# One shorter first load, narrow last gate blocks and row-wise stores in a conditioned decoder step

## The chip, the cores and the metric

The kernel runs on all 8 cores of one Trainium2 chip. Each core takes 128 of the 1024 prompt positions and one of the eight sample rows; nothing passes between the cores, and each core reads the whole of the weights for itself. The metric is the time on the device in microseconds of the slowest core; lower is better.

## The reference

One layer of a trunk with two groups of inputs, a prompt (1024 positions) and eight samples, which share the weights. D is 1024, all numbers are fp32.

```python
mod = silu(c) @ w_ada + b_ada                      # six parts of 1024 columns
sh1, sc1, g1, sh2, sc2, g2 = split(mod, 6)
h = rmsnorm(x, norm1_g) * (1 + sc1) + sh1
y, new_pool, new_sconv, new_conf = mixer(h, ...)   # pooling, short convolution, Conformer
x = x + g1 * y
h = rmsnorm(x, norm2_g) * (1 + sc2) + sh2
x = x + g2 * (square(relu(h @ w_ff1)) @ w_ff2)
y = rmsnorm(x, final_g)
```

The change is about the first loads, about g2 (the "gate" below) in the last two lines, and about storing y. The mixer's pooling divides a running sum by the count of positions in its window, which differs from the window's width only at the first positions of the sequence, and multiplies each group of 64 channels by its own 64x64 matrix.

## The kernel before

**Loads.** SP issues all of them on one queue: a table of small parameters (`pack`, line 419, 998 words a partition), the inputs (`x`, line 420, 8 x 159 words a partition), then 70 loads of weights into 11 slots of 1 MB (line 427). A slot is filled again when its readers are done (the waits at line 401 and those beside it). The last of the 70 hold the gate's weights: blocks 0, 1 and 2 with 1 MB each, then the two halves of block 3 with 0.5 MB each. POOL clears some tiles (lines 440 to 443), issues eight loads of single rows that hold the gate's bias and the final gain (`qrows`, line 448), and unpacks parts of the table.

**Start.** ScalarE waits for the table and computes a sigmoid (line 500), waits for x and squares it (line 503). TensorE, kept busy by dummy products (line 919), sums the squares over the channels (line 966) and then takes the first blocks of modulation weights as they land (line 929). POOL computes the pooling from line 469 to 488; its result is used at line 1050.

**Middle.** TensorE goes through the input projection, the mixer, the output projection and the MLP in an order written out by hand. In the MLP, ff1 tiles (line 979) alternate with ff2 tiles (line 1122); the ff2 weights are split by ScalarE (line 608) and VectorE (line 842) into two parts, and VectorE adds up the sample's part (line 850).

**Tail.** g2 is computed in four blocks of 256 columns. The products of a block (`gate_units`, line 1136) sum over 1024 rows in two halves of 512; in each half four products run side by side in the four quadrants of the array, so the block leaves four partial sums in four groups of 32 rows. VectorE adds the bias, which lies in row 0 and row 31 of each group (`add_gate_rows`, line 863). A product with a selecting matrix then sums the groups and spreads the prompt's row over all 128 partitions (`spread_gate`, line 1147); a second one does so for the sample's row, in one quadrant for each block (line 1171). VectorE multiplies the MLP's result by the spread gate and adds x (`gate_block`, lines 879 and 881); ScalarE squares each finished block with a running sum (line 627). TensorE's order is: block 1, spreads 0 and 1, block 2, the sample's column sums (line 1163), spread 2, block 3, spread 3, four sample spreads. VectorE's order is: the bias addition of block 1, blocks 0 and 1, the bias addition of block 2, first half times the final gain (line 888), block 2, the bias addition of block 3, the sum of three squares (line 892), block 3, then the sample's product and sum (lines 899 and 901), reciprocal, second half of y (line 906), and the sample's output row (line 912). ScalarE takes the last root (line 642), squares the sample (line 645), takes its root (line 648), and scales the first half of y (line 652).

**Stores.** y is stored in two column halves of 512: the second by SP (line 432), the first by ScalarE (line 655). SP then stores the sample's output, four rows of 256 words taken from every 32nd partition (line 434), and waits for all (lines 435 and 436). `new_out`, the new states, is stored by SP behind the last weight load (line 430).

Of the kernel before, what the change touches and what calls it, by code (L numbers as in the profile page):

```python
# [19 lines left out]
PBUF, SK, CK = 15, 3, 31  # L20
HALO = CK - 1
# [35 lines left out]
MODS_COL = 320  # L57

# [45 lines left out]
GATE_BLOCKS = 4  # L104
QROW_N = (GATE_BLOCKS + 1) * QCOLS
GATE_UNITS = [("gate", j, part) for j in range(GATE_BLOCKS) for part in range(2)]
# [77 lines left out]
for _name, _n in (("c", KD * 2), ("b_ada", 6 * KD), ("norm1", KD), ("norm2", KD), ("pscale", POOL_C),  # L184
                  ("sconv_w", SK * CONV_C), ("conf_w", CK * CONV_C), ("conf_b", CONV_C), ("ln_g", CONV_C),
                  ("ln_b", CONV_C), ("mask", 1), ("rcount", POOL_C * POOL_OUT), ("st_pool", POOL_C * PBUF),
                  ("st_sconv", CONV_C * (SK - 1)), ("st_conf", CONV_C * HALO), ("pool_w", POOL_C * P), ("ident", P), ("sel", 2),
                  ("selq", QUADS)):
    PACK[_name] = (PACK_N, PACK_N + _n)
    PACK_N += _n  # L190

# [8 lines left out]
def build_program():  # L200
# [5 lines left out]
    x_in = dram_in("x_in", [P, KD, COLS])  # L206
    pack_in = dram_in("pack_in", [P, PACK_N])
# [3 lines left out]
    ys_out = nc.dram_tensor("ys_out", [QUADS, QCOLS], F32, kind="ExternalOutput").ap()  # L211
# [10 lines left out]
    with es:  # L222
# [6 lines left out]
        x = sb("x", [P, KD, COLS])  # L229
# [3 lines left out]
        pack = sb("pack", [P, PACK_N])  # L233
        qrows = sb("qrows", [P, QROW_N])
        ones = sb("ones", [P, P])
        spread = sb("spread", [P, QUADS, P])
# [6 lines left out]
        gate_rows = sb("gate_rows", [P, GATE_BLOCKS, QCOLS])  # L243
# [55 lines left out]
        pool_w = packed("pool_w").rearrange("p (c n) -> p c n", c=POOL_C)  # L299
        ident = packed("ident")  # L300

        gate_bias = qrows[:, 0:GATE_BLOCKS * QCOLS].rearrange("p (j n) -> p j n", j=GATE_BLOCKS)
        final_rows = qrows[:, GATE_BLOCKS * QCOLS:QROW_N]

# [16 lines left out]
        GATE_BANKS = (3, 4, 0, 1)  # L321
# [4 lines left out]
        pack_loaded = sem("pack_loaded")  # L326
        x_loaded = sem("x_loaded")
# [4 lines left out]
        states_placed = sem("states_placed")  # L332
        csig_ready = sem("csig_ready")
# [36 lines left out]
        gate_rows_ready = sem("gate_rows_ready")  # L370
        gate_spread = sem("gate_spread")
# [15 lines left out]
        y_stored = sem("y_stored")  # L387
        first_half_stored = sem("first_half_stored")
# [22 lines left out]

        def in_width(n):
            return COLS - FIRST_COL[IN_TILES[n][0]]
# [25 lines left out]
        def _(gp):  # L439
            nc.gpsimd.memset(qrows[:], 0.0).then_inc(cleared, 1)  # L440
            nc.gpsimd.memset(ones[:], 1.0)
            nc.gpsimd.memset(eps[:], EPS)
            nc.gpsimd.memset(cact[:], 0.0).then_inc(cleared, 1)  # L443
            gp.wait_ge(cleared, 1)
# [5 lines left out]
            gp.wait_ge(pack_loaded, 16)  # L450
# [32 lines left out]
            for g in range(len(WINDOWS)):  # L483
                c, rows = g // 2, slice(g % 2 * P // 2, (g % 2 + 1) * P // 2)
                done = step(nc.gpsimd.tensor_mul(pool_d[rows, c, :], sums[g][rows, c, PBUF:POOL_EXT],
                                                 rcount[rows, c, :]))
# [11 lines left out]
        def _(act):  # L498
            act.wait_ge(pack_loaded, 16)
            nc.scalar.activation(csig[:], c_in, ACT.Sigmoid).then_inc(csig_ready, 1)  # L500
            act.wait_ge(x_loaded, 16)
            act.wait_ge(cleared, 2)
            nc.scalar.activation(sq[:], x[:], ACT.Square).then_inc(squares_ready, 1)
# [16 lines left out]
            nc.scalar.activation(preload[:], eps[:], ACT.Sigmoid)  # L520
            for b in range(KD):
# [102 lines left out]
            def square_block(j):  # L624
                act.wait_ge(x2_ready, j + 1)
# [16 lines left out]
            nc.scalar.activation(tail[:, 1:2], ssq[:, GATE_BLOCKS - 1:GATE_BLOCKS], ACT.Sqrt, bias=tail[:, 0:1],  # L642
                                 scale=1.0 / D).then_inc(last_root, 1)
# [11 lines left out]
            act.dma_start(y_out[:, 0:D // 2], y_sb[:, 0:D // 2]).then_inc(first_half_stored, 16)  # L655
            act.wait_ge(first_half_stored, 16)

        @block.vector
        def _(v):
# [7 lines left out]
            def inverse_root(count, n):  # L667
# [4 lines left out]
            v.wait_ge(cleared, 2)  # L672
            nc.vector.tensor_mul(cact[:, :, PROMPT_ROW:PROMPT_ROW + 1], c_in[:, :, 0:1], csig[:, :, 0:1])
            nc.vector.tensor_mul(cact[:, :, SAMPLE_ROW:SAMPLE_ROW + 1], c_in[:, :, 1:2], csig[:, :, 1:2]
                                 ).then_inc(cact_ready, 1)
            step(nc.vector.scalar_tensor_tensor(gain1_bias[:], b_ada[:, SC1 * KD:(SC1 + 1) * KD], 1.0, packed("norm1"),
# [3 lines left out]
            scaled = step(nc.vector.tensor_mul(xn[:], x[:], rstd[:].unsqueeze(1).broadcast_to([P, KD, COLS])))  # L680
# [179 lines left out]
            def add_gate_rows(j):  # L860
                v.wait_ge(ada_used, MOD_AT[("gate", j, 1)] + 1)
# [416 lines left out]
```

## Time and profile before

| what | us |
|---|---|
| median of 2 runs | 241.68 (241.45 to 241.9) |
| the profiled execution, its own time | 242.56 |
| its span, slowest core (core 0) | 240.7 |
| spans of the 8 cores | 237.0 to 240.7 |
| products of gate block 1 start (core 0) | 224.90 |
| sample's store issued (core 0) | 237.01 |

The span goes from the first to the last instruction of a core; the time holds what lies around it as well. The profile names each instruction by engine, line and operand. A number in brackets behind an instruction is the idle time of its engine before it, with what ended that.

### The profile page before, as it was taken

The page shows a single profiled execution, that of the slowest core. Times are in us where ns is not written, and L with a number is a line of the kernel's source. Part 1 is how long each engine was busy: PE and PEld are TensorE (multiplying, and loading weights), DVE is VectorE, ACT ScalarE, POOL GpSimd, SP SyncE. Part 2 cuts the span into 40 slices and gives each one's busy share as a digit, 9 for nine tenths or more (in the row PEclk, how much of TensorE's full clock was granted, in tenths as well). Part 3 has the DMA queues.
Part 4 walks back from the last instruction along what each step waited for, and adds up shares of the span by engine and source line. Part 5 has one row for each costly group of instructions (what it writes and reads, how often), then busy time and mean ns, then how long its engine had stood idle before and what let it go on. Part 6 is the DMA issues. An engine that isn't in the chain of part 4 may idle for free.

```text
span 240.7 us, 5386 instructions; the slowest of 8 cores (237.0 to 240.7 us)
## 1 busy us (share of the span) xinstructions
PE 215.8 (90%) x1770; PEld 186.9 (78%) x1770; DVE 145.4 (60%) x300; ACT 95.4 (40%) x223; POOL 15.1 (6%) x38
## 2 busy tenths in 40 slices
PE   5779976999989999999999898999999999997950
PEld 5656756999989689965889797998999888884510
DVE  0043333399996243230477687788888878788772
ACT  2283530121001272230265553556655555664141
POOL 8400000002702000000000000000000000000000
PEclk9999997999999999999999999999999999999995
DMA  7899999999999999999999999999999999999302
GB/s 188 258 318 329 334 334 319 328 331 346 321 331 343 321 336 321 349 344 319 336 330 336 321 331 334 340 336 329 330 349 330 336 328 330 350 317 336 138 7 89
DMA packets 11090, 74.03 MB, mean 308 GB/s; under 512 B 1460, under 2 KB 1592, under 8 KB 2488
## 3 DMA queue, kind: packets, MB, share of 16 engines
q1 hardware_dynamic: 10664, 73.39, 91.6%
q8 instruction: 15, 0.25, 0.5%
q10 hardware_dynamic: 144, 0.26, 0.3%
q14 instruction: 11, 0.09, 0.2%
q0 software_dynamic: 256, 0.04, 0.2%
HBM read 73.03 MB, written 0.66 MB: 306 GB/s over the span
## 4 chain that ended last, share of the span: by engine, by line
PE 45%; DMA 41%; DVE 5%; issue 3%; SPq 2%; ACT 2%; DVEq 0%; ACTq 0%
DMA raw<-w_stream 41%; PE banks L979 28%; PE banks L1122 7%; PE banks L951 4%; SPq L427 2%; DVE dc L743 2%; PE banks L1001 1%; PE banks L1042 1%; PE banks L1147 1%; PE banks L966 1%; PE banks L1081 1%; DVE xn L879 1%; DVE xn L881 1%; DVE acc_s L850 1%; PE banks L1136 0%
## 5 line engine op out<-in xcount | busy, mean ns | idle before, releaser
L979 PEld LDWEIGHTS banks<-hf,raw 128*128 128x128 f32 x784 | 96.0, 193 | 8.8 <-issue 6.8
L979 PE MATMUL banks<-hf,raw 128*128 128x129 f32 (+3 forms) x784 | 97.9, 282 | 4.0 <-DMA raw<-w_stream 3.6
L842 DVE TENSOR_TENSOR wlo<-raw,whi 128x1024 fp32r<-128x1024 f32 x32 | 39.2, 1225 | 19.9 <-ACT whi L608 19.9
L850 DVE SCALAR_TENSOR_TENSOR acc_s<-raw,hidf,acc_s 128x1024 f32<-128x1024 f32 x31 | 39.6, 1278 | 0.0
L1122 PE MATMUL banks<-whi,hid 128*128 128x512 f32 x128 | 37.6, 415 | 1.3 <-ACT whi L608 1.3
L608 ACT CAST whi<-raw 128x1024 fp32r<-128x1024 f32 x32 | 33.2, 1041 | 2.3 <-DMA raw<-w_stream 2.0
L1122 PEld LDWEIGHTS banks<-whi,hid 128*128 128x128 f32 x128 | 21.7, 189 | 4.9 <-issue 2.1
L743 DVE SCALAR_TENSOR_TENSOR dc<-gl_ext,pack,dc 128x128 f32<-128x128 f32 x78 | 24.2, 376 | 1.1 <-issue 0.2
L588 ACT ACTIVATE relu<-banks 128x129 f32<-128x129 f32 x32 | 8.9, 280 | 34.6 <-PE banks L979 34.6
L1122 PE MATMUL banks<-wlo,hid 128*128 128x512 f32 x64 | 20.2, 397 | 0.2 <-DVE wlo L842 0.2
L919 PEld LDWEIGHTS banks<-ones 128*128 128x128 f32 x96 | 14.0, 226 | 6.5 <-issue 6.5
L919 PE MATMUL banks<-ones 128*128 128x128 f32 x96 | 16.1, 323 | 2.8 <-POOL cact L443 2.8
L979 PEld LDWEIGHTS banks<-y,raw 128*128 128x128 f32 x128 | 14.4, 191 | 0.4 <-issue 0.4
L979 PE MATMUL banks<-y,raw 128*128 128x129 f32 x128 | 14.7, 275 | 0.0
L1122 PEld LDWEIGHTS banks<-wlo,hid 128*128 128x128 f32 x64 | 11.5, 187 | 4.2 <-issue 1.2
L596 ACT ACTIVATE hidf<-relu 128x129 f32<-128x129 f32 x32 | 10.0, 313 | 6.0 <-ACT relu L588 5.6
L929 PE MATMUL banks<-raw,cact 128*32 128x256 f32 x128 | 8.6, 384 | 4.0 <-DMA raw<-w_stream 4.0
L951 PE MATMUL banks<-raw,cact 128*32 128x256 f32 x192 | 11.7, 382 | 0.2 <-DMA raw<-w_stream 0.2
L516 ACT COPY ada_rows<-banks 128x256 f32<-128x256 f32 x11 | 4.1, 369 | 18.6 <-PE banks L929 11.0
L602 ACT CAST hid<-hidf 128x128 fp32r<-128x128 f32 x32 | 9.6, 299 | 4.6 <-ACT hidf L596 0.4
L836 DVE TENSOR_TENSOR hid<-hidf,hid 128x128 fp32r<-128x128 f32 x32 | 9.2, 287 | 3.2 <-ACT hid L602 2.5
L687 DVE TENSOR_SCALAR gain<-banks,pack,gain_bias 128x2 f32<-128x2 f32 x8 | 2.2, 278 | 13.7 <-PE banks L941 13.7
(144 smaller groups left out, 152.9 us busy)
## 6 DMA issues: line engine op xcount, KB each, us to landing
raw<-w_stream SPq DMA_DIRECT2D x67, 1024.0 KB, 30.9
raw<-w_stream SPq DMA_DIRECT2D x3, 512.0 KB, 26.9
x<-x_in SPq DMA_DIRECT2D x1, 636.0 KB, 6.1
pack<-pack_in SPq DMA_DIRECT2D x1, 499.0 KB, 3.6
y_out<-sq SPq DMA_DIRECT2D x1, 256.0 KB
y_out<-sq ACTq DMA_DIRECT2D x1, 256.0 KB, 2.0
qrows<-q_in POOLq DMA_DIRECT2D x8, 5.0 KB, 8.5
new_out<-new SPq DMA_DIRECT2D x1, 126.0 KB, 26.9
```

The costliest lines, as they stand in the source:

```text
L588: nc.scalar.activation(relu[:, f % 2, :], banks[:, bank_of(("ff1", f)), 0:OUT_N], ACT.Relu).then_inc(act_read, 1)
L596: nc.scalar.activation(hidf[:, f % HID_SLOTS, :], relu[:, f % 2, :], ACT.Square).then_inc(hid_f_ready, 1)
L602: nc.scalar.copy(hid[:, f % HID_SLOTS, 0, :], hidf[:, f % HID_SLOTS, 0:TOK]).then_inc(hid_hi_ready, 1)
L608: nc.scalar.copy(whi[:, f % W2_SLOTS, :], slot(("ff2", f, 0))).then_inc(hi_ready, 1)
L743: last_tap[c] = step(nc.vector.scalar_tensor_tensor(dc[:, c, 0:TOK], src, conf_w[:, c, t:t + 1], dc[:, c, 0:TOK], ALU.mult, ALU.add))
L836: nc.vector.tensor_sub(hid[:, s, 1, :], hidf[:, s, 0:TOK], hid[:, s, 0, :].bitcast(F32)).then_inc(hid_ready, 1)
L842: nc.vector.tensor_sub(wlo[:, s, :], slot(("ff2", f, 0)), whi[:, s, :].bitcast(F32)).then_inc(lo_ready, 1)
L850: nc.vector.scalar_tensor_tensor(acc_s[:], slot(unit), weight, acc_s[:], ALU.mult, ALU.add).then_inc(w2_read, 1)
L919: nc.tensor.matmul(banks[:, BUSY_BANK, 0:P], ones[:], ones[:], start=True, stop=True, skip_group_check=True)
L951: last = nc.tensor.matmul(banks[j * C_ROWS:(j + 1) * C_ROWS, ADA_BANK, 0:QCOLS], cact[:, k, :], slot(unit)[:, j * QCOLS:(j + 1) * QCOLS], ...
L979: last = nc.tensor.matmul(banks[:, bank_of(tile), 0:src.shape[-1]], slot(unit)[:, k * P:(k + 1) * P], src, start=(k == 0), stop=(k == KD - ...
L1122: last = nc.tensor.matmul(banks[:, half, :], hid[:, s, i % 2, :], (whi if i < 2 else wlo)[:, w, cs], start=(f == 0 and i == 0), stop=(f == ...
```

## The change

The table and x become one load (`head`). The table is shorter: the identity matrix is built on POOL with `affine_select`, the pooling matrices are sent without their zero blocks and placed by VectorE, and of the reciprocal counts only the first 16 positions are sent, with one number for the others (POOL then multiplies twice for each window). The gate's last 256 columns, block 3, become blocks 3 and 4 with 128 columns each; each has all its 1024 rows in one load of 0.5 MB. The bias of block 4 comes in by a product of its own ahead of time; its rows are copied by ScalarE, not added by VectorE. The sample's spreads are taken apart and moved between the others, the sample's column sums go ahead of block 2, and the sample's square goes from ScalarE to VectorE. y is stored in two halves of 64 rows, the sample as 16 rows from every 8th partition, of which the host takes four.

```diff
         @block.sync
         def _(sp):
-            sp.dma_start(pack[:], pack_in).then_inc(pack_loaded, 16)
-            sp.dma_start(x[:], x_in).then_inc(x_loaded, 16)
+            sp.dma_start(head[:], head_in).then_inc(head_loaded, 16)
...
             sp.wait_ge(out_ready[1], 1)
-            sp.dma_start(y_out[:, D // 2:D], y_sb[:, D // 2:D]).then_inc(y_stored, 16)
+            sp.wait_ge(out_ready[0], 1)
+            sp.dma_start(y_out[0:P // 2, :], y_sb[0:P // 2, :]).then_inc(first_rows_stored, 16)
             sp.wait_ge(sample_out_ready, 1)
-            sp.dma_start(ys_out, ys_sb[SAMPLE_ROW:P:C_ROWS, :]).then_inc(y_stored, 16)
-            sp.wait_ge(y_stored, 2 * 16)
+            sp.dma_start(ys_out, ys_sb[YS_STEP - 1:P:YS_STEP, :]).then_inc(sample_stored, 16)
+            sp.wait_ge(first_rows_stored, 16)
+            sp.wait_ge(sample_stored, 16)
...
         @block.gpsimd
...
+            nc.gpsimd.memset(pool_w[:], 0.0).then_inc(cleared, 1)
             nc.gpsimd.memset(cact[:], 0.0).then_inc(cleared, 1)
-            gp.wait_ge(cleared, 1)
+            gp.wait_ge(cleared, 3)
+            nc.gpsimd.affine_select(ident, ones[:], [[-1, P]], ALU.is_equal, 0.0, base=0, channel_multiplier=1
+                                    ).then_inc(ident_ready, 1)
...
         @block.scalar
-            act.wait_ge(pack_loaded, 16)
+            act.wait_ge(head_loaded, 16)
             nc.scalar.activation(csig[:], c_in, ACT.Sigmoid).then_inc(csig_ready, 1)
-            act.wait_ge(x_loaded, 16)
...
-            for j in range(GATE_BLOCKS - 1):
-                square_block(j)
-            square_block(GATE_BLOCKS - 1)
-            act.wait_ge(x2_squared, GATE_BLOCKS)
+            square_block(0)
+            square_block(1)
+            act.wait_ge(ada_used, MOD_AT[("gate", LAST_GATE, 0)] + 1)
+            nc.scalar.copy(gate_rows[:, gate_cols(LAST_GATE)], gate_psum(LAST_GATE)).then_inc(last_rows_ready, 1)
+            square_block(2)
+            square_block(3)
+            act.wait_ge(x2_squared, QUADS)
...
-            act.wait_ge(sample_ready, 1)
-            nc.scalar.activation(sample_junk, x2s[:], ACT.Square, accum_out=ssq[:, 5:6]
-                                 ).then_inc(sample_squared, 1)
...
             act.wait_ge(out_ready[0], 1)
-            act.dma_start(y_out[:, 0:D // 2], y_sb[:, 0:D // 2]).then_inc(first_half_stored, 16)
-            act.wait_ge(first_half_stored, 16)
+            act.wait_ge(out_ready[1], 1)
+            act.dma_start(y_out[P // 2:P, :], y_sb[P // 2:P, :]).then_inc(last_rows_stored, 16)
+            act.wait_ge(last_rows_stored, 16)
...
         @block.vector
...
             add_gate_rows(1)
             gate_block(0)
             gate_block(1)
-            add_gate_rows(2)
             v.wait_ge(x2_ready, 2)
             nc.vector.tensor_mul(y_sb[:, 0:D // 2], x2[:, 0:D // 2], fgb[:, 0:D // 2]).then_inc(x2_scaled, 1)
+            add_gate_rows(2)
+            add_gate_rows(3)
             gate_block(2)
-            add_gate_rows(3)
-            v.wait_ge(x2_squared, GATE_BLOCKS - 1)
+            gate_block(3)
+            v.wait_ge(x2_squared, QUADS - 1)
...
-            gate_block(3)
             v.wait_ge(sample_copied, 1)
             v.wait_ge(sample_gate_spread, 1)
-            done = step(nc.vector.tensor_mul(x2s[:], x2s[:], banks[:, SIDE_BANK, 0:QCOLS]))
-            v.wait_ge(v_step, done)
+            times_gate = step(nc.vector.tensor_mul(x2s[:], x2s[:], banks[:, SIDE_BANK, 0:QCOLS]))
+            gate_block(LAST_GATE)
+            v.wait_ge(v_step, times_gate)
             nc.vector.tensor_add(x2s[:], x2s[:], xs_q[:]).then_inc(sample_ready, 1)
+            v.wait_ge(sample_ready, 1)
+            nc.vector.scalar_tensor_tensor(sample_junk, x2s[:], 1.0, x2s[:], ALU.mult, ALU.mult, accum_out=ssq[:, 5:6]
+                                           ).then_inc(sample_squared, 1)
...
         @block.tensor
...
             gate_units(1)
             spread_gate(0)
             spread_gate(1)
-            gate_units(2)
             pe.wait_ge(w2_read, FF_C)
...
             last.then_inc(sample_summed, 1)
+            spread_to_sample(0, gate_rows, start=True, stop=True)
+            spread_to_sample(1, gate_rows, start=True, stop=True)
+
+            pe.wait_ge(x2_ready, 1)
+            spread_to_all(LAST_GATE, gate_bias, start=True, stop=False)
+            gate_units(2)
+            gate_units(3)
             spread_gate(2)
-            gate_units(3)
+            spread_to_sample(2, gate_rows, start=True, stop=True)
+            gate_units(LAST_GATE)
             spread_gate(3)
...
+            spread_to_sample(3, gate_rows, start=True, stop=True)
+            spread_to_sample(LAST_GATE, gate_bias, start=True, stop=False)
+            pe.wait_ge(last_rows_ready, 1)
+            spread_to_sample(LAST_GATE, gate_rows, start=False, stop=True).then_inc(sample_gate_spread, 1)
+            spread_to_all(LAST_GATE, gate_rows, start=False, stop=True).then_inc(gate_spread, 1)
```

`spread_to_all` and `spread_to_sample` are the products of lines 1147 and 1171, for one block each and of its width; `gate_units` of a narrow block takes both halves from one load and signals once.

## Rows read from the trace of the kernel before

**Rows 1.** The head of the profile's page: the span.

```profile
span 240.7 us, 5386 instructions; the slowest of 8 cores (237.0 to 240.7 us)
```

**Rows 2.** Busy time by stretch, core 0: length, engines, TensorE clock, DMA share, GB/s.

```profile
2.00:6.00 4.00, 3.20 (x15) 3.23 (x16) 0.00 (x0) 1.28 (x1) 3.78 (x11) 1.00 1.09 283
...
39.00:112.00 73.00, 70.81 (x686) 65.37 (x686) 39.93 (x136) 15.08 (x41) 7.71 (x16) 0.98 1.00 333
...
147.00:218.00 71.00, 70.27 (x482) 62.96 (x482) 57.19 (x67) 40.04 (x86) 0.00 (x0) 1.00 1.00 335
```

**Rows 3.** The chain that ended last: two of its three longest pieces (start, us, what).

```profile
7.46 31.45 DMA raw<-w_stream
...
193.05 31.71 DMA raw<-w_stream
```

**Rows 4.** Timeline of the tail, TensorE: start, us, line, operands, idle time before.

```profile
224.90 1.07 PE L1136 MATMUL banks<-raw,cact 128*32 128x256 f32 x16
227.38 1.07 PE L1136 MATMUL banks<-raw,cact 128*32 128x256 f32 x16
228.25 0.64 PE L1163 MATMUL banks<-acc_s,ones 128*32 128x256 f32 x8
...
229.22 0.67 PE L1147 MATMUL banks<-gate_rows,pick_p 128*128 128x256 f32 x2 [0.34 <-DVE gate_rows L863]
...
231.67 0.67 PE L1147 MATMUL banks<-gate_rows,pick_p 128*128 128x256 f32 x2 [0.78 <-DVE gate_rows L863]
```

**Rows 5.** Busy time by stretch, core 0, the end of the weight stream.

```profile
228.00:229.00 1.00, 0.89 (x19) 0.31 (x8) 0.82 (x4) 0.00 (x1) 0.00 (x0) 1.00 0.06 25
...
229.40:229.80 0.40, 0.40 (x2) 0.09 (x1) 0.27 (x1) 0.40 (x3) 0.00 (x0) 1.00 0.05 18
229.80:230.20 0.40, 0.40 (x9) 0.29 (x12) 0.13 (x1) 0.38 (x2) 0.00 (x0) 1.00 0.00 0
```

**Rows 6.** Timeline of the first 13 us.

```profile
4.71 1.28 ACT L500 ACT_TABLE_LOAD   x1 [4.71 <-DMA pack<-pack_in]
...
7.80 1.26 ACT L503 ACTIVATE sq<-x 128x1272 f32<-128x1272 f32 x1 [1.59 <-DMA x<-x_in]
...
12.60 1.07 PE L929 MATMUL banks<-raw,cact 128*32 128x256 f32 x16 [0.98 <-DMA raw<-w_stream]
```

**Rows 7.** Timeline around the pooling, POOL and TensorE.

```profile
65.03 0.75 POOL L488 TENSOR_TENSOR pool_d<-pool_d,u_ext 128x288 f32<-128x288 f32 x1
...
79.68 0.65 PE L1050 MATMUL banks<-pool_d,pack 128*128 128x144 f32 x4
```

**Rows 8.** VectorE and ScalarE: a 128-column group of the page, then the tail's timeline.

```profile
L836 DVE TENSOR_TENSOR hid<-hidf,hid 128x128 fp32r<-128x128 f32 x32 | 9.2, 287 | 3.2 <-ACT hid L602 2.5
...
233.04 0.42 DVE L881 TENSOR_TENSOR xn<-xn,x1t 128x256 f32<-128x256 f32 x1
...
234.42 0.42 ACT L645 ACTIVATE gate<-x2s 128x256 f32<-128x256 f32 x1
...
236.43 0.48 DVE L912 SCALAR_TENSOR_TENSOR ys_sb<-x2s,tail,qrows 128x256 f32<-128x256 f32 x1 [0.17 <-DVE tail L909]
```

**Rows 9.** The stores: timeline; SP's wait; the page's landing and queue; GB/s in 0.15 us slices from 235.

```profile
235.78 0.34 SPq L432 DMA_DIRECT2D y_out<-sq  x1
...
236.68 0.37 ACTq L655 DMA_DIRECT2D y_out<-sq  x1
237.01 0.65 SPq L434 DMA_DIRECT2D ys_out<-ys_sb  x1
...
SPq L435 <- DMA ys_out<-ys_sb: 2.2, 1, 2.2
...
y_out<-sq ACTq DMA_DIRECT2D x1, 256.0 KB, 2.0
...
GB/s 0 0 0 0 0 0 0 0 0 0 82 355 355 396 410 151 0 328 396 410 369 253 69 0 0 0 0 7 0 0 0 0 0 0 0 0 0 0 0 55
...
q14 instruction: 11, 0.09, 0.2%
```

More of the change, by code:

```diff
@@ L57 @@
 MODS_COL = 320
+YS_ROWS = 16
+YS_STEP = P // YS_ROWS
 EARLY_FF = 3
@@ L99, in mlp_units @@
     return units
-GATE_BLOCKS = 4
-QROW_N = (GATE_BLOCKS + 1) * QCOLS
-GATE_UNITS = [("gate", j, part) for j in range(GATE_BLOCKS) for part in range(2)]
+GATE_COLS = [(0, QCOLS), (QCOLS, QCOLS), (2 * QCOLS, QCOLS), (3 * QCOLS, P), (3 * QCOLS + P, P)]
+WIDE_GATES, GATE_BLOCKS = 3, len(GATE_COLS)
+LAST_GATE = GATE_BLOCKS - 1
+QROW_N = D + QCOLS
+GATE_UNITS = [("gate", j, part) for j in range(WIDE_GATES) for part in range(2)]
+GATE_UNITS += [("gate", j, 0) for j in range(WIDE_GATES, GATE_BLOCKS)]
 FIRST_MODS = [("mod1", b, half) for b in range(KD) for half in range(2)]
@@ L410, in slot, with gate_cols, gate_psum @@
             return raw[:, at, j * D:(j + 1) * D]
+        def gate_cols(j):
+            return slice(GATE_COLS[j][0], sum(GATE_COLS[j]))
+        def gate_psum(j):
+            return banks[:, GATE_ROWS_BANKS[j % 2], 0:GATE_COLS[j][1]]
         def in_width(n):
@@ L484, in _ @@
                 c, rows = g // 2, slice(g % 2 * P // 2, (g % 2 + 1) * P // 2)
[L485 to L486 removed]
+                nc.gpsimd.tensor_mul(pool_d[rows, c, 0:COUNTED], sums[g][rows, c, PBUF:PBUF + COUNTED],
+                                     rcount[rows, c, :])
+                done = step(nc.gpsimd.tensor_scalar_mul(pool_d[rows, c, COUNTED:POOL_OUT],
+                                                        sums[g][rows, c, PBUF + COUNTED:POOL_EXT],
+                                                        packed("rwindow")[rows, c:c + 1]))
             gp.wait_ge(gp_step, done)
@@ L675, in _ @@
                                  ).then_inc(cact_ready, 1)
+            v.wait_ge(head_loaded, 16)
+            for h in range(2):
+                rows = slice(h * P // 2, (h + 1) * P // 2)
+                nc.vector.tensor_copy(pool_w[rows, :, h * P // 2:(h + 1) * P // 2],
+                                      packed("pool_w")[rows, :].rearrange("p (c n) -> p c n", c=POOL_C)
+                                      ).then_inc(pool_w_placed, 1)
             step(nc.vector.scalar_tensor_tensor(gain1_bias[:], b_ada[:, SC1 * KD:(SC1 + 1) * KD], 1.0, packed("norm1"),
@@ L1206 @@
         "ff2": arr(w_ff2)[0].reshape(FF_C, 1, P, D),
-        "gate": ada_parts[:, G2].reshape(2, QUADS, P, GATE_BLOCKS, QCOLS).transpose(3, 0, 2, 1, 4).reshape(
-            GATE_BLOCKS, 2, P, D),
-    }
+        "gate": {},
+    }
+    wide = ada_parts[:, G2].reshape(2, QUADS, P, QUADS, QCOLS).transpose(3, 0, 2, 1, 4).reshape(QUADS, 2, P, D)
+    narrow = ada_parts[:, G2].reshape(KD, P, KD, P).transpose(2, 1, 0, 3).reshape(KD, P, D)
+    for _, j, part in GATE_UNITS:
+        w["gate"][j, part] = wide[j, part] if j < WIDE_GATES else narrow[GATE_COLS[j][0] // P]
     w_of = {u: w[u[0]][u[1], u[2]] for g in GROUPS for u in g}
@@ L1219 @@
     }
-    pw = np.zeros((POOL_C, P, P), np.float32)
-    for g in range(len(WINDOWS)):
-        at = slice(g % 2 * P // 2, (g % 2 + 1) * P // 2)
-        pw[g // 2, at, at] = arr(pool_w)[0, g]
+    pw = arr(pool_w)[0].reshape(POOL_C, 2, P // 2, P // 2).transpose(1, 2, 0, 3).reshape(P, POOL_C * P // 2)
     def taps(w, c):
@@ L1236 @@
         xt[SAMPLE] = x_s[core]
-        count = np.empty((P, POOL_C, POOL_OUT), np.float32)
+        count = np.empty((P, POOL_C, COUNTED), np.float32)
+        window = np.empty((P, POOL_C), np.float32)
         for g, w in enumerate(WINDOWS):
             rows = slice(g % 2 * P // 2, (g % 2 + 1) * P // 2)
-            count[rows, g // 2, :] = 1.0 / w
-            count[rows, g // 2, 0:TOK] = 1.0 / np.minimum(np.arange(core * TOK, (core + 1) * TOK) + 1, w)
+            window[rows, g // 2] = 1.0 / w
+            count[rows, g // 2, :] = 1.0 / np.minimum(core * TOK + np.arange(COUNTED) + 1, w)
         parts = {
@@ L1262 @@
     y_p = np.concatenate([r["y_out"] for r in res.results])[None]
-    y_s = np.stack([r["ys_out"].reshape(1, D) for r in res.results])
+    y_s = np.stack([r["ys_out"][YS_ROWS // QUADS - 1::YS_ROWS // QUADS].reshape(1, D) for r in res.results])
     def rows(core, name, c):
```

111 lines of the change are left out of this document (64 added, 47 removed).

## The prediction

> **What bounds the kernel now.** I read the span first: 240.7 us on the slowest of eight cores, where the others end from 237.0 on [rows 1]. All steps below are worked out on that core. The profiled execution took 242.56 us, 1.86 more than its span, and is 0.88 above the 241.68 median, so I work out a difference against the profiled execution and take it off the median.
>
> Then the stretches. From 39 to 112 us and from 147 to 218 us the DMA engines are busy at a share of 1.00 and move 333 to 335 GB/s, while TensorE is busy for 70.81 of 73 and 70.27 of 71 us [rows 2]. Both are full, so the chain of waits has to say which leads. It has three long pieces that are nothing but one weight load between its issue and its landing, each over 31 us ([rows 3] has the first and the last). A load that lands 31 us after its issue stands behind some ten loads of 1 MB. The queue is never empty, and the landing times are set by bytes alone. The last of these pieces ends at 224.76, and the products of gate block 1 start at 224.90 [rows 4]. So up to there a byte less is time less, and after it the order of a few dozen small instructions counts, 15.8 us of them. I call 224.90 t = 0 from here on.
>
> **Head: one shorter load.** Before, the table is 998 words a partition (499 KB) and x 1272 (636 KB). The new table has 488: the counts shrink from 288 words to 34, the pooling weights from 256 to 128, the identity of 128 goes. That is 510 words x 4 B x 128 = 261 KB less. At the 283 GB/s of 2 to 6 us this is 0.92 us, at the steady 333 it is 0.78 [rows 2]. The stream's end trails off: 25 GB/s at 228 to 229, one engine of sixteen still working [rows 5]; its sixteenth, 16.3 KB, is 0.65 us. I take 0.75, with 0.65 and 0.92 as ends if bytes decide, and 0 if they do not.
>
> What could eat it at the start: the sigmoid's table load begins when the table has landed, at 4.71, and now waits for the whole 880 KB. Between the landing of the table (4.71) and of x (about 7.7) the 880 KB come at 4.71 + (880-499)/636 x 3.0 = 6.5. Table load 1.28 and sigmoid bring the squares to about 8.05 instead of 7.80, the column sums 0.25 later too. But the first gate products wait at 12.60 for a load with 0.98 us of idle time before them [rows 6]; that load comes 0.75 earlier, which leaves 0.23 of idle time against a delay of 0.25. So no more than some hundredths stick, and the following products are paced by loads up to 39 us. If that cover were gone, 0.25 us would be lost.
>
> POOL gains a memset and the building of the identity before its eight row loads, and four more small multiplications in the pooling. The identity and weights are first wanted long after; the pooled result is ready at 65.78 and used at 79.68, 13.9 us later [rows 7]. VectorE's two copies of pooling weights stand where it waits for the square root. These edits cost nothing; without the cover each would cost a few tenths.
>
> **Tail: what is removed, added and moved.** I lay out the new order with the durations of the trace. Block 1 and spreads 0 and 1 keep their places and end at 2.5.
>
> TensorE next does the sample's sums (0.64, so far after block 2 [rows 4]), then two sample spreads and the bias of the last block. The trace has none of these alone. Two sample spreads use two of four quadrants for two passes, so between 0.2 and the 0.64 of the sums with four; I take 0.45, near the sums. The bias spread has half the columns of a full spread of 0.67: 0.35 to 0.67, and I take 0.5. Block 2 thus starts at 3.85, where it started 2.48 after block 1. It ends at 4.9. Block 3, eight products of half width, lies between half and all of 1.07; I take 0.6: 5.35. VectorE's bias addition of block 2 (0.42, [rows 8] has an instruction of that size) follows at 5.1 to 5.5; the product of the first half with the final gain, which stood behind them, now stands ahead and is done by 4.5. That of block 3 (128 columns, 0.29 [rows 8]) ends at 5.75. Spread 2 runs from 5.65 to 6.35, before from 4.32 to 4.99. Then its sample spread and block 4: 6.6 to 7.2. Here lies what the narrow block is for: one load completes it. The loads end between 229.4 and 229.8 [rows 5], t = 4.9 at most, so block 4 waits for TensorE, not for its load.
>
> Spread 3 (half width) ends at 7.6, where the last spread used to end at 7.44. But block 4 follows: ScalarE copies its rows from 7.35 to 7.65 (queued behind this copy are squares 2 and 3, and VectorE's sum of three squares waits for square 2), then come three small sample products, a wait, and the last spread, done at 8.8. So the last spread comes 1.35 later relative to block 1.
>
> VectorE: block 2 from 6.5 to 7.4, block 3 (narrow) 7.8 to 8.45, the sum to 8.8, the sample's product 9.15, block 4 to 9.75 (x2 complete; before 8.56 [rows 8]), the sample's sum 10.1 and its square on VectorE 10.7 (0.48, before 0.42 plus an accumulator read on ScalarE [rows 8]). ScalarE: last square 9.9 to 10.4, root 10.85. VectorE: reciprocal and second half of y to 12.05. TensorE's sample total, ScalarE's root and first half of y: 12.45, where the store of that half went out at 11.78. The sample row: 12.3 to 12.8, before 11.53 to 12.01. The sample's square no longer stands behind the last square on ScalarE; that gives back half of the 1.35. The computing tail is 0.8 longer. My estimates of small products could move this by 0.5 either way.
>
> **Stores.** Before, y's second half is issued at 10.88, the first at 11.78, the sample at 12.11 for 0.65; SP waits 2.2 more, and 0.8 pass to the end, 15.78 [rows 9]. Now both row halves wait for both results and go at 12.5 together; the sample is queued behind one on SP and issued at 12.85. Each half moves for 0.85 us on all engines (two humps in the GB/s row [rows 9]), so two at once need 1.7: with the 2.0 to landing that the page gives for ScalarE's store alone, plus 0.85, 15.35. The sample, with an issue between 0.34 (a y half) and 0.65, and 2.2 to landing, comes at 15.4 to 15.7. With 0.8 to the end: 16.15 to 16.5, middle 16.3. Against 15.78 the tail is 0.5 longer.
>
> A rule bears on the sample. Its four rows took SP 0.65 us to issue where 128 rows took 0.34, and the GB/s row has one lone packet near 239.1, long after the others [rows 9]. The Trainium skill (DMA: Bandwidth & Descriptors, Why a DMA increments its semaphore by 16 and not by 1) says that a copy uses at most as many engines as divide its slowest dimension, and that the issuing sequencer writes the missing increments itself. By that rule 16 rows spare the extra write, 0.31 us by the two issue rows; the tail would then end at 16.15, not 16.3, and the median come to 241.25. The same page (Rules for kernel authors) advises against two transfers of disjoint partition halves, as they share the same engines; the two humps agree, and by it the halves together end no earlier than one store would.
>
> **The sum.** Head -0.75, tail +0.5: -0.25 us. Profiled execution 242.56 - 0.25 = 242.3; median 241.68 - 0.25 = 241.4.
>
> **Rivals.**
> A, faster: the sample's 16 rows land with the y halves and the stores overlap better than two humps in turn. The lone late packet speaks for it. Then the last landing is 12.5 + 2.0 + 0.2 = 14.7, the end 15.5, the tail -0.3, and with the head -1.05: 240.6. It decides if 16 rows land within 1.8 us of their issue.
> B, slower: the stores, all waiting for one moment, become the bound. Both halves share sixteen engines, the sample stands behind one of them, and an engine that is held up, as by the instruction packets of queue q14 that the page counts, now holds up all three. Price: sample issue 12.85 + 0.65, then 2.2 + 0.85 behind the halves, 0.8: 17.35, tail +1.55, with the head +0.8: 242.5. It decides if the sample's landing takes more than 2.5 us. Against it: 4 KB or 16 KB is little to wait for.
> C, the change does not do what it says: the 261 KB bring nothing at 224.9, because the slowest core there waits for a single late engine whose work is not the head. Tail alone: +0.5, 242.2. Against it stands the share of 1.00 throughout [rows 2].
>
> **Chances.** Forecast (241.0 to 241.8) 0.45, A 0.22, B 0.18, C 0.15. The range reaches to A and B: 240.3 to 242.6. About 2% (4.8 us) is what a measurement of this kernel tells from no change, and every case lies within it: faster by more 0.02, within 0.96, slower by more 0.02, the remainders for something that no row shows.
>
> **What would show it.** Right: the first gate products start at 11.9 instead of 12.6, the products of block 1 at 224.1 to 224.3; block 2 starts 3.8 after block 1, the last spread ends 8.8 after it, x2 is complete at 9.75; both y issues stand within 0.1 us of each other 12.5 after it. Wrong: block 1 at 224.9 or later (C); block 4 idle before a load (my reading of the stream's end fails); the sample's landing more than 2.5 or less than 1.8 after its issue (B, A); block 2 starting under 3 after block 1, by which the tail would not lengthen and the time come to 240.9.

## The result, and the profile after

The change makes the kernel slower by half a per cent. The median is 243.35 us, against 242.03 us of before on the same chip, and the ratio is 1.0052 (95% interval 1.0039 to 1.0065), some 1.25 us. Forecast were 241.4 us and -0.25 us. The profiled execution took 243.15 us; its span, on the slowest core (core 4), comes from the page, with the landings of the first load and of the three stores:

```profile
span 241.6 us, 5459 instructions; the slowest of 8 cores (238.2 to 241.6 us)
...
head<-head_in SPq DMA_DIRECT2D x1, 880.0 KB, 6.8
y_out<-sq SPq DMA_DIRECT2D x1, 256.0 KB, 3.1
y_out<-sq ACTq DMA_DIRECT2D x1, 256.0 KB, 4.0
...
ys_out<-ys_sb SPq DMA_DIRECT2D x1, 16.0 KB, 3.9
```

The landings answer to [rows 9]: ScalarE's half of y landed 2.0 us after its issue, now 4.0. The start, from the timeline of core 4:

```profile
1.06 0.40 SPq L440 DMA_DIRECT2D head<-head_in  x1
...
7.91 1.28 ACT L528 ACT_TABLE_LOAD   x1 [7.91 <-DMA head<-head_in]
...
9.33 1.25 ACT L530 ACTIVATE sq<-head 128x1272 f32<-128x1272 f32 x1
...
10.72 4.58 PE L1005 MATMUL banks<-sq,ones 128*128 128x159 f32 x16 [3.04 <-ACT sq L530]
15.23 0.65 PE L968 MATMUL banks<-raw,cact 128*32 128x256 f32 x4
```

and the same core by stretches, with the columns of [rows 2]:

```profile
2.00:6.00 4.00, 2.96 (x14) 2.99 (x15) 0.00 (x0) 0.00 (x0) 3.61 (x11) 1.00 0.94 226
10.70:15.30 4.60, 4.58 (x20) 4.27 (x24) 0.00 (x0) 0.00 (x0) 0.00 (x0) 0.50 1.00 309
39.00:112.00 73.00, 69.14 (x674) 63.29 (x674) 40.84 (x142) 15.08 (x41) 9.71 (x20) 1.00 1.00 333
147.00:218.00 71.00, 71.00 (x489) 63.90 (x487) 58.76 (x68) 41.00 (x91) 0.00 (x0) 1.00 1.00 335
```

On this core the start is later than in [rows 6]: squares at 9.33 instead of 7.80, first gate products at 15.23 instead of 12.60. It is not so on all cores. The first gate products come at 11.09 to 11.77 on cores 1, 2, 5 and 6 and at 14.26 to 15.33 on the other four, and before they came at 12.33 to 14.35. The middle is what it was: share 1.00, 333 and 335 GB/s. Gate block 1 starts at 223.81 where it started at 224.90 [rows 4]. So on the slowest core the kernel is ahead up to there, and it loses all of that and more behind it. The tail in the timeline of core 4 (t = 0 is 223.81, as in the prediction):

```profile
223.81 1.07 PE L1181 MATMUL banks<-raw,cact 128*32 128x256 f32 x16
...
226.25 0.64 PE L1217 MATMUL banks<-acc_s,ones 128*32 128x256 f32 x8
...
227.66 1.51 PE L1181 MATMUL banks<-raw,cact 128*32 128x256 f32 x32
...
232.28 0.49 PE L1189 MATMUL banks<-gate_rows,pick_p 128*128 128x128 f32 x2
...
233.51 0.29 DVE L916 TENSOR_TENSOR xn<-xn,x1t 128x128 f32<-128x128 f32 x1
...
235.44 0.71 ACT L680 ACTIVATE sq<-sq,tail 128x512 f32<-128x512 f32 x1
...
236.23 0.56 SPq L453 DMA_DIRECT2D y_out<-sq  x1
236.28 0.56 ACTq L684 DMA_DIRECT2D y_out<-sq  x1
236.28 0.48 DVE L951 SCALAR_TENSOR_TENSOR ys_sb<-x2s,tail,qrows 128x256 f32<-128x256 f32 x1 [0.17 <-DVE tail L948]
...
236.91 0.52 SPq L455 DMA_DIRECT2D ys_out<-ys_sb  x1
```

Block 2 starts at t = 3.85, the last spread ends at 8.96, x2 is complete at 9.99, both stores of y go at 12.42 and 12.47, VectorE's row for the sample (`ys_sb`) runs from 12.47 to 12.95, and its store goes at 13.10. The end of the span is t = 17.75, and 5.3 us of that lie behind the first store. These 5.3 us in the view of DMA traffic, cut into 40 slices from 236.2 to 241.5, with the packets of each queue (q1 is SP's, q10 ScalarE's) and the share of 16 engines' time that they took:

```profile
GB/s 0 0 0 0 0 0 0 0 0 309 185 278 185 93 309 124 124 340 31 248 340 185 441 371 247 224 101 0 8 0 0 0 0 0 0 0 0 0 0 0
...
q1 hardware_dynamic: 112, 0.28, 26.6%
q10 hardware_dynamic: 80, 0.26, 14.3%
q14 instruction: 1, 0.01, 0.4%
```

The two halves go one behind the other, as in [rows 9], but the first now moves at some 200 GB/s where each hump stood at 330 to 410. SP's packets took 26.6% of 16 x 5.3 us, 22.6 us; ScalarE's 14.3%, 12.1 us, for the same 256 KB (the sample adds under 1 us to SP's). SP's list of waits has the end of it:

```profile
SPq L456 <- DMA y_out<-sq: 1.9, 1, 1.9
SPq L457 <- DMA ys_out<-ys_sb: 1.4, 1, 1.4
```

It waits another 1.4 us for the sample after its y half is home. The lone 8 GB/s near the end of the row of GB/s is the last part of the sample.

In what follows "the tail" is the time from the start of gate block 1 on a core to the end of that core's span, from the timelines of one profiled execution, as the mean of eight cores: 15.64 us before (15.29 to 16.47), 17.76 after (17.70 to 17.91). Ratios stand below only where a kernel and before ran at like clocks on the same chip (for e4 and e6 to e8 that was near 0.88 on every core); of e3, e9 to e12 and e17 only the tail is read, and in e9 to e12 only on the cores whose mean clock was above 0.96 (two in e9, six in the others). e2, with the tail of before, gave 15.52, and e12, with one wait of it moved, 15.33, so a difference of 0.3 us or less between two tails says little.

### The profile page after: what moved, and what is told of

Same layout as the page of the kernel before. It is cut to its first block, busy times and chain, and to the rows that moved or that the text cites. A ratio compares the mean times of both kernels' runs of the same rounds, so it can differ in the third digit from the quotient of the medians.

```text
span 241.6 us, 5459 instructions; the slowest of 8 cores (238.2 to 241.6 us)
## 1 busy us (share of the span) xinstructions
PE 217.7 (90%) x1794; PEld 188.5 (78%) x1794; DVE 145.3 (60%) x306; ACT 94.5 (39%) x222; POOL 17.6 (7%) x44
## 4 chain that ended last, share of the span: by engine, by line
PE 68%; DMA 21%; DVE 3%; SPq 2%; issue 2%; ACT 1%; DVEq 0%; ACTq 0%
PE banks L1018 40%; DMA raw<-w_stream 21%; PE banks L1163 18%; PE banks L990 2%; SPq L447 2%; PE banks L1181 2%; PE banks L1040 1%; PE banks L1189 1%; PE banks L1081 1%; PE banks L958 1%; PE banks L1005 1%; DVE wlo L877 1%; PE banks L980 0%; PE banks L968 0%; ACT whi L636 0%
## 5 line engine op out<-in xcount | busy, mean ns | idle before, releaser
L1018 PEld LDWEIGHTS banks<-hf,raw 128*128 128x128 f32 x784 | 94.9, 191 | 3.2 <-issue 0.7
L1018 PE MATMUL banks<-hf,raw 128*128 128x129 f32 (+3 forms) x784 | 95.5, 278 | 0.4 <-DVE hf L864 0.4
L778 DVE SCALAR_TENSOR_TENSOR dc<-gl_ext,head,dc 128x128 f32<-128x128 f32 x78 | 23.8, 372 | 0.8
L990 PE MATMUL banks<-raw,cact 128*32 128x256 f32 x192 | 13.0, 405 | 3.0 <-DMA raw<-w_stream 3.0
L1018 PE MATMUL banks<-y,raw 128*128 128x129 f32 x128 | 14.7, 275 | 0.0
L543 ACT COPY ada_rows<-banks 128x256 f32<-128x256 f32 x11 | 4.0, 367 | 21.9 <-PE banks L990 12.1
L990 PEld LDWEIGHTS banks<-raw,cact 128*32 128x32 f32 x192 | 6.2, 115 | 7.3 <-issue 4.7
L968 PE MATMUL banks<-raw,cact 128*32 128x256 f32 x128 | 9.4, 413 | 2.0 <-DMA raw<-w_stream 2.0
```

The lines of the kernel that those rows point to most:

```text
L778: last_tap[c] = step(nc.vector.scalar_tensor_tensor(dc[:, c, 0:TOK], src, conf_w[:, c, t:t + 1], dc[:, c, 0:TOK], ALU.mult, ALU.add))
L968: last = nc.tensor.matmul(rows_psum(b)[j * C_ROWS:(j + 1) * C_ROWS, :], cact[:, half * QUADS + j, :], slot(unit)[:, j * QCOLS:(j + 1) * QC ...
L990: last = nc.tensor.matmul(banks[j * C_ROWS:(j + 1) * C_ROWS, ADA_BANK, 0:QCOLS], cact[:, k, :], slot(unit)[:, j * QCOLS:(j + 1) * QCOLS], ...
L1018: last = nc.tensor.matmul(banks[:, bank_of(tile), 0:src.shape[-1]], slot(unit)[:, k * P:(k + 1) * P], src, start=(k == 0), stop=(k == KD - ...
```

## The experiments

My theory after the result: head -0.8 us, new order of the tail +0.8, stores +1.35, where the last could be the form of the rows or the one moment at which all stores go. The rival: the stores cost nothing, and the order or the head does.

| kernel | what it is | tail, us | ratio to before (95%) |
|---|---|---|---|
| before | | 15.64 | |
| after | | 17.76 | 1.0052 (1.0039 to 1.0065) |
| e1 | after, y in column halves, each when ready | 16.10 | 0.9967 (0.9937 to 0.9996) |
| e2 | before, with the new head alone | 15.52 | 0.9958 (0.9938 to 0.9979) |
| e3 | after, with the old gate blocks and order | 17.36 | |
| e4 | before, with 16 sample rows | 15.48 | 1.0013 (0.9987 to 1.0040) |
| e5 | after, column halves issued together | 16.77 | 1.0004 (0.9986 to 1.0022) |
| e6 | before, with head and 16 rows | 15.38 | 0.9944 (0.9920 to 0.9968) |
| e7 | after, even and odd rows | 17.18 | 1.0018 (0.9992 to 1.0044) |
| e8, e18 | after, y in one store | 16.11, 16.04 | 0.9992 (0.9968 to 1.0015), 0.9970 (0.9941 to 0.9999) |
| e9 | after, ScalarE's last wait moved to SP | 17.78 | |
| e10 | e6, last wait moved to SP | 15.38 | |
| e11 | e5, last wait moved to SP | 16.79 | |
| e12 | before, last wait moved to SP | 15.33 | |
| e13 | after, ScalarE shifted by 30 instructions | 17.30 | 1.0029 (1.0008 to 1.0051) |
| e14 | e6, shifted by 30 | 14.99 | 0.9917 (0.9895 to 0.9940) |
| e15 | e6, shifted by one | 17.33 | 1.0029 (1.0002 to 1.0056) |
| e16 | before, shifted by 30 | 14.70 | 0.9963 (0.9941 to 0.9985) |
| e17 | e5, shifted by 30 | 16.19 | |

**The parts one by one: e1, e2, e3, e5.** e1 puts the stores of before into the change (each engine waits for its own half alone), e5 the same halves with both waits kept:

```diff
-            sp.wait_ge(out_ready[0], 1)
-            sp.dma_start(y_out[0:P // 2, :], y_sb[0:P // 2, :]).then_inc(first_rows_stored, 16)
+            sp.dma_start(y_out[:, D // 2:D], y_sb[:, D // 2:D]).then_inc(first_rows_stored, 16)
...
-            act.wait_ge(out_ready[1], 1)
-            act.dma_start(y_out[P // 2:P, :], y_sb[P // 2:P, :]).then_inc(last_rows_stored, 16)
+            act.dma_start(y_out[:, 0:D // 2], y_sb[:, 0:D // 2]).then_inc(last_rows_stored, 16)
```

e2 is the change with tail, gate blocks and stores of before; e3 is e2 with the new stores. Expected of them:

> The changed kernel with y stored as before: two column halves, each issued as soon as its own half is ready; the sample still as 16 rows. Theory 1 (the two stores of 64 rows, both waiting for both results, cost about 1.35 us, the new order of the tail 0.8, the shorter head gives 0.8 back): 1.3 us less than the changed kernel, level with the kernel before (ratio 1.000), and from the products of gate block 1 to the end of the span 16.4 us instead of 17.7. Theory 2 (the stores cost nothing; the order of the tail or the head is what costs): no change from the changed kernel, ratio 1.005, 17.7 us.

> Only the head of the change: one shorter load, identity and pooling weights built on the core, counts in two parts; gate blocks, order of the tail and stores as before. Theory 1: the stream is 261 KB shorter and paces everything, so 0.8 us less than before, ratio 0.9967. Rival (rival C of the prediction: the bytes bring nothing, because the later table, the cold clock in the first sums or a single late engine eats them): ratio 1.000 or above.

> The changed kernel with four wide gate blocks and the order of the tail of before; head, row stores and 16 sample rows stay. Theory 1: the tail's order costs 0.8 us, so ratio 1.002 (0.55 us above before), and from block 1 to the first store's issue about 11.6 instead of 12.4 us. Theory 2 (the order of the tail is the whole cost): ratio 0.997. If the order costs nothing: 1.005.

> The changed kernel with column halves instead of row halves, but issued together after both results, as in the change. If what costs is that both stores are issued at one moment: as the changed kernel, ratio 1.005, and 5.3 us from the first store's issue to the end of the span. If what costs is the form (64 partitions with 4 KB each): 1.000 to 1.002, and 4.0 to 4.5 us.

e2 shows the head's gain: 0.42% is 1.0 us (0.5 to 1.5 by its interval), with a tail like that of before. e1 is faster than before, so it looked as if the head and the new order together pay and the row stores take it away: 17.76 against 16.10. That reading did not last: e1 also lacks the instruction packet that is found below, and before without that packet (e16) is as fast, 0.9963 against e1's 0.9967. e5 lies between. Its 16.77 looked like 0.7 us for issuing together and 1.0 for the rows. e3 brought something else. Its first store goes 11.5 to 11.8 us after block 1, as expected. Its tail was expected 0.8 us shorter than the change's and is 0.4 shorter, with this row in ScalarE's timeline (core 4), where the change has 0.56:

```profile
231.66 2.54 ACTq L683 DMA_DIRECT2D y_out<-sq  x1
```

**The rows: e7, e8, e18.** e7 deals the rows out in turn, still 64 rows of 4 KB a store; e8 and e18 (one kernel, two chips) store all 128 rows by SP:

```diff
-            sp.dma_start(y_out[0:P // 2, :], y_sb[0:P // 2, :]).then_inc(first_rows_stored, 16)
+            sp.dma_start(y_out[0:P:2, :], y_sb[0:P:2, :]).then_inc(first_rows_stored, 16)
...
-            act.dma_start(y_out[P // 2:P, :], y_sb[P // 2:P, :]).then_inc(last_rows_stored, 16)
+            act.dma_start(y_out[1:P:2, :], y_sb[1:P:2, :]).then_inc(last_rows_stored, 16)
```

```diff
-            sp.dma_start(y_out[0:P // 2, :], y_sb[0:P // 2, :]).then_inc(first_rows_stored, 16)
+            sp.dma_start(y_out[:], y_sb[:]).then_inc(first_rows_stored, 16)
...
-            act.wait_ge(out_ready[0], 1)
-            act.wait_ge(out_ready[1], 1)
-            act.dma_start(y_out[P // 2:P, :], y_sb[P // 2:P, :]).then_inc(last_rows_stored, 16)
-            act.wait_ge(last_rows_stored, 16)
```

> The change, with y's rows dealt out as even rows to SP and odd rows to ScalarE instead of first and last half; 64 rows of 4 KB in each store as before. Theory (the price of the row halves is where the 64 partitions lie: by the Trainium skill, SBUF - State Buffer, Door 1: The DMA port swizzle, partitions 0 to 63 reach half of the 16 ports): 4 KB packets of 0.16 to 0.18 us, first y issue to end 4.3 us, block 1 to end 16.8, ratio 1.000. Rival (64 rows of 4 KB are slow wherever they lie): packets of 0.32 us in the first store, 5.3 us, ratio 1.005.

> The change, with y stored whole, 128 rows of 4 KB in one store by SP. Theory (all partitions are reached, and the two stores of the kernel that issues two column halves together ran one behind the other anyway): packets of 0.16 to 0.18 us, first y issue to end 4.2 us, block 1 to end 16.7, ratio 1.000. Rival (the length of a packet, 4 KB, is the price): packets over 0.3 us, 5.3 us or more, ratio 1.005.

> The change with y in one store of 128 rows by SP, as tried on the other chip, for its ratio. Theory (y issue to end 3.5 us, against 4.8 of two row halves without the packet and 5.3 with it): block 1 to end 16.1 us, ratio 0.997. Rival (the time of the other chip, 0.9992, holds here): ratio 0.999.

The DMA traffic of e7, core 4, 252 to 257 us:

```profile
GB/s 0 0 0 0 0 0 0 0 0 0 0 33 459 426 360 459 328 426 361 426 360 360 213 99 74 0 0 8 0 0 0 0 0 0 0 0 0 0 0 0
...
q1 hardware_dynamic: 112, 0.28, 14.7%
q10 hardware_dynamic: 80, 0.26, 14.3%
```

SP's packets now take 14.7% of 16 x 5 us, 11.8 us instead of 22.6, and the tail is 0.58 shorter. Only the partitions differ, so that the first store takes partitions 0 to 63 is what halves its rate. The Trainium skill (SBUF — State Buffer, Door 1: The DMA port swizzle) says that such a half reaches eight of 16 ports, with 196 GB/s measured at 1 MiB; the 200 GB/s here agree. The change's second store, partitions 64 to 127, does not: its 12.1 us are the full rate (more on it in the last section). The first bytes of e7 still move 1.1 us after the issue, in the twelfth slice of the row, and its 64 rows take as long to issue as the change's. One store of 128 rows is free of both; of e18, core 4, 231.7 to 235.3 us:

```profile
GB/s 0 0 0 0 0 0 0 0 0 228 410 410 364 364 364 501 319 501 455 364 410 364 455 319 103 80 0 0 0 0 0 0 0 0 0 0 0 0 0 0
```

Its issue takes 0.34 us, its bytes start 0.8 us after that began, and the span ends 3.6 us after it, against 5.3 with the two halves; the tail is 16.04, 1.7 less than the change's. Some 0.5 of the 1.7 is the instruction packet below, which both kernels with one store lack; so e8 came out 0.6 us under the 16.7 expected of it.

**The sample's rows: e4, e6.** The four rows of before become 16, alone and with the head:

```diff
-            sp.dma_start(ys_out, ys_sb[SAMPLE_ROW:P:C_ROWS, :]).then_inc(y_stored, 16)
+            sp.dma_start(ys_out, ys_sb[P // 16 - 1:P:P // 16, :]).then_inc(y_stored, 16)
```

> Before, with nothing changed but the sample's store: 16 rows instead of four. In the kernel with the head alone the last two parts of the sample's landing stood 0.8 to 1.4 us behind the y half's last. Theory (those parts are what the four-row form costs): from the start of gate block 1 to the end of the span 14.9 us instead of 15.5, ratio 0.997. Rival (SP's last wait ends with something else, and the row count costs nothing): 15.5 us, ratio 1.000.

> The change with the gate blocks, the order of the tail and the y stores of before; head and 16-row sample stay. Theory (the new order of the tail costs what was predicted, 0.8 us, and the 16 rows gain 0.65): gate block 1 to end 14.9 us, ratio 0.993, against 0.9967 of the kernel that has the new order and otherwise the same parts. Rival (the new order costs nothing): ratio 0.9965 and 15.9 us or so from block 1 to the end.

My theory fell: 15.48 and 15.38, where 14.9 was expected of both. 16 rows have a part that lands late too. In every kernel of these with a late part, an instruction packet of queue q14 moves in the last 2.6 us, as in the row of q14 under the change's traffic; in e1 and e8, without a late part, the view shows none.

**The instruction packet: e9 to e17.** The trace has 574 instructions on ScalarE in the kernels with the packet, 573 in e1, 570 in e8, 575 in e3, where a packet moves while the store is being issued. I first took away ScalarE's last instruction, its wait for its store, and let SP wait instead, in the change (e9), in e6 (e10), in e5 (e11) and in before (e12):

```diff
-            act.wait_ge(last_rows_stored, 16)
+            sp.wait_ge(last_rows_stored, 16)
```

> The change, with ScalarE's last instruction, the wait for its own store, moved to SP. Where ScalarE has 574 instructions in the trace, an instruction packet of 8 KB moves on queue q14 1.8 to 2.5 us before the end and the last part of the sample lands 0.4 to 1.4 us behind the others; with 573 or fewer the packet comes after the end and all parts land within 0.05 us. Theory (ScalarE's instruction count sets when the packet is fetched, and it holds up one part of the sample): no such packet in the last 5 us, block 1 to end 17.35 us instead of 17.8, ratio 1.0035. Rival (the packet belongs to another engine or to the time): 17.8 us, ratio 1.005.

> Head and 16-row sample of the change, tail and column stores of before, and ScalarE's last wait moved to SP. Theory (the parts of the sample wait for the fetch): no instruction packet in the last 4 us, block 1 to end 14.7 us instead of 15.4 to 15.5, ratio 0.9925. Rival (the count does not matter): 15.4 us, ratio 0.9955.

> The change with two column halves issued together, ScalarE's last wait moved to SP; this has ScalarE's instruction count of the kernel with early column halves. Theory (of the 0.7 us between those two kernels nearly all was the fetch): block 1 to end 16.2 us instead of 16.8, ratio 0.9975. Rival (issuing both halves at one moment costs 0.7 by itself): 16.8 us, ratio 1.0005.

> Before, with only ScalarE's last wait moved to SP. Theory (fetch): no instruction packet in the last 3 us, block 1 to end 14.9 us instead of 15.6, ratio 0.997. Rival: nothing changes, ratio 1.000.

All four have 573, and the count was not it: 17.78, 15.38, 16.79 and 15.33 us, with the packet where it was. But that instruction stands behind the store, and e1 lacks one ahead of it. So I shifted ScalarE's instructions from their start, where it waits for the first load anyway: 30 waits on a signal long given (e13, e14, e16, e17), or one (e15):

```diff
+            for _ in range(30):
+                act.wait_ge(cleared, 1)
             act.wait_ge(head_loaded, 16)
```

> The change, with 30 more waits on ScalarE at the very start, where it waits for the head load anyway, each on a signal long given. Theory (the instruction packet is fetched when ScalarE comes to a certain place in its instructions, which lay right behind its store and now lies 30 instructions further up): no instruction packet in the last 5 us, all 16 parts of the sample land within 0.5 us, block 1 to end 17.3 us instead of 17.76, ratio 1.003. Rival (another engine's packet, or one that comes by time): it stays at 1.9 us before the end, 17.76 us, ratio 1.005.

> Head and 16-row sample of the change, tail and column stores of before, and the 30 waits on ScalarE. Theory (fetch by place): block 1 to end 14.7 us instead of 15.4, ratio 0.9925. Rival: 15.4, ratio 0.9955.

> The same with one more wait on ScalarE in place of 30. Theory (fetch by place; the place moves from right behind the store onto the store, as in the kernel with old order and row stores): ScalarE's store instruction takes over 2 us instead of 0.37, block 1 to end over 16 us. Rival: 0.37 us, 15.4 us.

> Before, with only the 30 waits on ScalarE. Theory (fetch by place): no instruction packet in the last 4 us, block 1 to end 14.9 us instead of 15.6, ratio 0.997. Rival: 15.6 us, ratio 1.000.

> The change with two column halves issued together, and the 30 waits on ScalarE. Theory (between this kernel and that with early column halves only the packet stood; the stores run one behind the other in either): block 1 to end 16.2 us instead of 16.8, ratio 0.9975. Rival (issuing together costs 0.3 us or more by itself): 16.4 us or more, ratio 0.9985 or more.

Four came within 0.3 us of the tail that the theory by place gave, and e15, of which it said over 16 us, gave 17.33. The traffic of e13, core 4, 232.6 to 237.4 us, is that of the change without the packet's line (on this core the packet now moves at 218.8, before gate block 1):

```profile
q1 hardware_dynamic: 112, 0.28, 29.3%
q10 hardware_dynamic: 80, 0.26, 15.7%
```

and SP waits 0.9 us for the sample instead of 1.4:

```profile
SPq L457 <- DMA ys_out<-ys_sb: 0.9, 1, 0.9
```

With column halves at one moment and no packet (e17, core 4, 231.9 to 235.5 us) the two halves move without the change's slow stretch, and the sample lands 2.3 us after its issue, against 3.4 in e13 and 3.9 in the change:

```profile
GB/s 0 0 0 0 0 0 0 0 0 114 296 387 364 387 387 364 387 387 364 387 387 387 364 387 341 228 92 0 0 0 0 0 0 0 0 0 0 0 0 0
...
ys_out<-ys_sb SPq DMA_DIRECT2D x1, 16.0 KB, 2.3
```

In before, shifted alike (e16, core 4), the 2.2 us of [rows 9] become 1.1:

```profile
SPq L435 <- DMA ys_out<-ys_sb: 1.1, 1, 1.1
```

and in e15 (core 4) the packet falls on the store itself, as in e3:

```profile
231.29 2.54 ACTq L683 DMA_DIRECT2D y_out<-sq  x1
```

So ScalarE's place in its instructions sets when the packet moves, and a packet among the stores holds up one part of the sample, or the store. e14 is faster than before, 238.23 us against 239.98 on its chip, and its ratio of 0.9917 stands against the change's 1.0052.

**The account.** Step by step, the tail goes from 15.64 without the packet to 14.70 (-0.94, e16; 0.1 of it is core 5 of before, whose stores went 0.6 us late); with 16 sample rows and the new head to 14.99 (+0.3, e14; a core whose two halves of y both came 0.75 us late makes 0.1 of it, and e4 shows no loss); with the new order to 16.10 (+1.1, e1); with both halves at one moment to 16.19 (+0.1, e17, too little to tell from none); with row halves to 17.30 (+1.1, e13); with the packet to 17.76 (+0.46). Of the price of row halves e7 puts some 0.6 down to the half rate. Another 0.4 stays between e7 and e5, which has column halves and the packet too; it goes with the 64 rows, whose issue takes 0.2 us longer and whose first bytes move 0.3 later. The head takes off 1.0. Together +1.1, and the ratio says 1.25.

## Why the prediction was wrong

**Head** (-0.75): near in its price, 1.0 us by e2, and rival C falls. Between e16 and e13, one execution each on one chip, gate block 1 moves from 221.07 to 220.33 in the mean of cores, the forecast's own size. What the head does at the start was right on four cores, where the first gate products come at 11.09 to 11.77 (forecast 11.9), and wrong on the other four. On core 4 the 880 KB landed at 7.9 and not at 6.5, since 2 to 6 us moved 226 GB/s and not 283; that 283 was core 0's, and the cores of before moved 196 to 283. TensorE, idle for 3.04 us after its dummy products, then ran the column sums at a granted clock of 0.50, the lower of its two levels (1.2 GHz), and the first gate products came at 15.23. Whether this costs anything at gate block 1 stays open: the four late cores of the change reach it at 223.48 in the mean and the four early ones at 222.49, but in e2 the even cores, late with 13.59 to 14.70, reach it at 220.26, and the odd ones, early with 11.30 to 11.39, at 220.21.

**Computing tail** (+0.8): right up to the stores. Block 2 at 3.85 (forecast 3.85), the last spread's end at 8.96 (8.8), x2 at 9.99 (9.75), both stores at 12.42 and 12.47 (12.5). The sample's issue, 13.10, is 0.25 later than worked out, and nearly all of that is VectorE's row for the sample, done at 12.95 and not 12.8, and the 0.15 from there to the issue. SP's longer issue of 64 rows makes only 0.05 of it: with column halves the sample goes at 13.06 (e17). By e14 and e1 the new order costs 1.1 us, sample included.

**Stores**: here the step failed. "Each half moves for 0.85 us on all engines" is a duration of column halves, 128 partitions of 2 KB, carried over to row halves of 64 partitions. The first of them moves for 1.3 us (ten slices of 0.13 in the traffic of the change), both start 0.3 later after their issue, and from the first issue to the end it is 5.3 us where 3.8 were worked out. The sum went by the sharing of engines alone, and the half rate was not in it. The Trainium skill's advice against two transfers of disjoint partition halves (DMA: Bandwidth & Descriptors, Rules for kernel authors) I cited only for that sharing, and the two humps that were said to agree with it are those of column halves. For column halves the sum holds: its tail of 16.3 lies between 16.19 without the packet (e17) and 16.77 with it (e5).

**The sample**: I read the lone packet near 239.1 as the price of four rows. It was a part held up by ScalarE's instruction packet. With 16 rows the issue is 0.60 us (e14), hardly under 0.65, so the 0.31 us worked out from the issue rows did not come. Rival A's ground, that lone packet, was gone with it: the sample landed 3.9 us after its issue, not within 1.8.

**Rival B** is nearest: the sample lands 3.9 us after its issue, over its 2.5. That its time is near is in good part luck, for its reasons do not carry the loss. That all stores wait for one moment costs 0.1 us (e17 against e1). That the halves share engines and the sample stands behind one of them holds for the column halves of e17 as well, and there the sample lands after 2.3 us. The packets of q14 cost 0.46 here and 0.8 to 0.9 in before, so they make the change look better. What B lacks is the form of the halves: 1.1 us for rows over columns.

## What to carry to other kernels

Take a duration over only to a transfer of the same form: how many partitions and which of them belong to the form. Store a finished tile like this one over all 128 partitions, in column parts as they become ready or in one piece. Where the last stores of a kernel are followed by a wait for a lone late part, look for an instruction packet among them in the DMA view, and shift the engine's instructions before any other cause is believed; one more instruction on ScalarE lengthened a tail from 15.38 to 17.33 us (e6 and e15).

## What the runs showed of the hardware

- The place of ScalarE's instruction packet is worth 0.4 to 0.9 us of tail beside the last stores (e6 against e14 0.4, the change against e13 0.5, e5 against e17 0.6, before against e16 0.9). Where it meets a store's issue, that issue takes 2.2 to 2.9 us instead of 0.37 (e15, all cores). The Trainium skill (Runtime: NRT & Kernel Launch, Instruction fetch mechanics) says that crossing a block of instructions is mostly hidden; what crossings cost in the middle of this kernel no run here shows, and in the last 5 us the runs decide otherwise.
- In the change the second store, partitions 64 to 127, moves at the full rate (12.1 us of packets for 256 KB, e13 the same) while the first needs 22.6. In e3, where ScalarE's store started alone, its packets took as long as SP's (20.1 and 21.3 us). What makes the second fast stays open; that it was already queued while the first moved is only a guess.
- Issuing 64 rows of 4 KB takes 0.56 us (the change, e7 0.57); 128 rows take SP 0.34, of 2 KB (e5) or of 4 KB (e18) alike.
